# Paged attention: ScalarE issues the loads of the values and reads their page numbers; SP issues those of the keys alone

**Profile.** One profiled execution on the slowest core, in us unless ns is written; L12 is line 12 of the kernel. 1 busy time (PEld: TensorE's weight loads), 2 busy tenths in 40 slices (PEclk: granted clock), 3 DMA queues, 4 the chain that ended last, 5 costly groups with the idle time before them and its releaser, 6 DMA issues. The chain is left out here.

```text
span 3420.8 us, 60114 instructions
## 1 busy us (share of the span) xinstructions
PE 3124.2 (91%) x22058; PEld 2828.8 (83%) x22058; DVE 1241.9 (36%) x2305; ACT 975.8 (29%) x1945; POOL 930.0 (27%) x825
## 2 busy tenths in 40 slices
PE   7999998996987998688999899999795999998997
PEld 6999998996886998456888666666595999998997
DVE  6433333334207333464200123222355433333335
ACT  5333332001101112354000244434326333332002
POOL 0444442333220221022111112112072444442331
PEclk9999999998998999899999999999897999999998
DMA  6222224211111111301111499998533222214212
GB/s 223 76 75 75 75 82 148 95 56 37 31 45 51 50 38 60 124 26 43 46 50 37 127 301 296 299 305 285 189 111 102 76 75 75 75 63 171 96 58 79
DMA packets 312589, 369.96 MB, mean 108 GB/s; under 512 B 24608, under 2 KB 209388, under 8 KB 311156
## 3 DMA queue, kind: packets, MB, share of 16 engines
q1 hardware_dynamic: 301012, 352.12, 31.7%
q0 software_dynamic: 11424, 15.76, 1.7%
HBM read 321.58 MB, written 46.20 MB: 108 GB/s over the span
## 5 line engine op out<-in xcount | busy, mean ns | idle before, releaser
L798 PE MATMUL u_b<-xc_hi_f,u_w_hi 128*128 128x272 f32 x2464 | 718.5, 292 | 33.7 <-DVE br L897 13.5
L798 PE MATMUL u_b<-xc_hi_f,u_w_lo 128*128 128x272 f32 x2464 | 716.3, 291 | 0.0
L798 PE MATMUL u_b<-xc_lo_f,u_w_hi 128*128 128x272 f32 x2464 | 712.8, 289 | 0.0
L798 PEld LDWEIGHTS u_b<-xc_hi_f,u_w_hi 128*128 128x128 f32 x2464 | 467.2, 190 | 35.4 <-issue 35.3
L798 PEld LDWEIGHTS u_b<-xc_lo_f,u_w_hi 128*128 128x128 f32 x2464 | 468.2, 190 | 0.0
L798 PEld LDWEIGHTS u_b<-xc_hi_f,u_w_lo 128*128 128x128 f32 x2464 | 467.0, 190 | 0.0
L767 POOL TENSOR_TENSOR u_w_lo<-br,u_w_hi 128x512 fp32r<-128x512 f32 x231 | 299.2, 1320 | 335.5 <-ACT u_w_hi L819 335.5
L897 DVE TENSOR_TENSOR br<-br,u_b 128x272 f32<-128x272 f32 x440 | 184.5, 436 | 552.1 <-PE u_b L798 546.6
L831 ACT COPY br<-u_b 128x272 f32<-128x272 f32 x352 | 126.5, 386 | 424.6 <-PE u_b L798 423.4
L1079 DVE SCALAR_TENSOR_TENSOR br<-f_acc,br 128x1092 f32 x80 | 103.5, 1294 | 323.9 <-PE f_acc L211 323.9
L2968 PEld LDWEIGHTS d_ktp<-ident_sb,br 128*128 128x128 f32 x1024 | 117.3, 145 | 82.3 <-DMA br<-cache_fox_k 45.5
(11 more groups left out here) (441 smaller groups left out, 6335.7 us busy)
## 6 DMA issues: line engine op xcount, KB each, us to landing
br<-cache_fox_k SPq DMA_DIRECT2D x256, 256.0 KB, 5.6
br<-cache_fox_v SPq DMA_DIRECT2D x256, 256.0 KB, 6.5
hid_d<-br SPq DMA_DIRECT2D x44, 544.0 KB, 3.2
mem<-w_ffn_down SPq DMA_DIRECT2D x80, 256.0 KB, 2.9
mem<-w_out SPq DMA_DIRECT2D x24, 512.0 KB, 4.1
mem<-w_ffn_gate SPq DMA_DIRECT2D x11, 1024.0 KB, 5.6
br<-w_ffn_up SPq DMA_DIRECT2D x11, 1024.0 KB, 5.5
br<-w_ffn_gate SPq DMA_DIRECT2D x11, 1024.0 KB, 5.7
```

The costliest lines, as they stand in the source:

```text
L798: mm = nc.tensor.matmul(dst, wt[:, q, k, :], src[:, q, k, :], start=(k == 0 and x == 0 and q not in (3, 6)), stop=(k == H - 1 and x == 2), ...
```

**Starting point.**

- Time, median of 3 runs: 3419.07 us (3416.07 to 3420.74)
- Profiled execution, its own time: 3422.63 us
- Profiled execution, span of its trace: 3420.8 us
- Granted TensorE clock, mean of the span: 0.955
- PE busy: 3124.2 us (91%)
- ACT busy: 975.8 us (29%)
- DVE busy: 1241.9 us (36%)
- 1935 to 2450 us: PE / ACT / DVE busy: 473.75 / 206.15 / 137.66 of 515 us
- 1935 to 2450 us: busy share of the DMA engines, rate: 0.90, 295 GB/s

**Computes.**

```python
PAST_LEN, PAGE_SIZE, DEC_BATCH, DEC_SEQ, H_F, D_F = 4096, 128, 8, 8, 8, 64
past_k = cache_fox_k[page_table].reshape(db, past_len, H_F, D_F)
past_v = cache_fox_v[page_table].reshape(db, past_len, H_F, D_F)
# in fox_attention, for the sample group:
s = jnp.einsum('bqhd,bkhd->bhqk', qi, k) * scale + (c_q - c_k)
p = jax.nn.softmax(s, axis=-1)
o = jnp.einsum('bhqk,bkhd->bqhd', p, v)
```

**Modification.** ACT gets a function that loads the four value pages of a quad: it waits until the slots are free, then for each page reads one page number into a register and issues one transfer. It is called after the exponentials of a step (two quads after the first step, then the quad two ahead, once per quad). The loop on SP keeps the page numbers and the loads of the keys. The slots, the conditions for their reuse, and the bytes moved stay as they were.

```diff
+        quad_of = {step_of(u): u for u in range(NSEQ * NPG // QUAD)}
...
                 with sp.Fori(0, CHUNKS - 1) as c:
-                    ahead, now = pages(c + 1), pages(c)
-                    for half in range(2):
-                        for s in range(half * QUAD, (half + 1) * QUAD):
-                            sp.wait_ge(k_turned, c * CH + (s + 1))
-                            sp.dma_start(k_in[:, s, :], keys[ahead[s]].rearrange("t h d -> t (h d)")).then_inc(k_ok[s], 16)
-                        sp.wait_ge(valued, c * 8 + (4 * half + 4))
-                        for s in range(half * QUAD, (half + 1) * QUAD):
-                            sp.dma_start(v_in[:, s, :], values[now[s]].rearrange("t h d -> t (h d)")).then_inc(v_ok[s], 16)
-                final = pages(CHUNKS - 1)
-                for half in range(2):
-                    sp.wait_ge(valued, 8 * (CHUNKS - 1) + 4 * half + 4)
-                    for s in range(half * QUAD, (half + 1) * QUAD):
-                        sp.dma_start(v_in[:, s, :], values[final[s]].rearrange("t h d -> t (h d)")).then_inc(v_ok[s], 16)
+                    ahead = pages(c + 1)
+                    for s in range(CH):
+                        sp.wait_ge(k_turned, c * CH + (s + 1))
+                        sp.dma_start(k_in[:, s, :], keys[ahead[s]].rearrange("t h d -> t (h d)")).then_inc(k_ok[s], 16)
+                sp.wait_ge(valued, NSEQ * NPG)
...
             def _(act):
...
+                def load_values(u):
+
+                    if u >= 2:
+                        act.wait_ge(valued, 8 + 4 * (u - 1))
+                    for i in range(QUAD):
+                        n = u * QUAD + i
+                        page = act.value_load(g.pages[0:1, n:n + 1], min_val=0, max_val=values.shape[0] - 1)
+                        act.dma_start(v_in[:, n % CH, :], values[page].rearrange("t h d -> t (h d)")).then_inc(v_ok[n % CH], 16)
...
                         exps(k)
                         if k % PIECES == PIECES - 1:
                             end_weights(k // PIECES)
+                        if k == 0:
+                            load_values(0)
+                            load_values(1)
+                        elif k - 1 in quad_of and quad_of[k - 1] + 2 < NSEQ * NPG // QUAD:
+                            load_values(quad_of[k - 1] + 2)
```

More of the change, by code:

```diff
@@ L2878, in _ @@
                 sp.dma_start(comb[:], io["comb"]).then_inc(const, 16)
-                keys, values = io["cache_fox_k"], io["cache_fox_v"]
+                keys = io["cache_fox_k"]
                 def pages(c):
@@ L3102, in _ @@
                 act.wait_ge(half_ok, 1)
+                values = io["cache_fox_v"]
+                def load_values(u):
[5 more added lines that the diff above has]
+                        act.dma_start(v_in[:, n % CH, :], values[page].rearrange("t h d -> t (h d)")).then_inc(v_ok[n % CH], 16)
                 def place(u, i):
```

**Effect.** Run time went up by 3.1%.

The changed kernel took 3524.55 us (median of 4, 3519.51 to 3530.70) against 3418.89 us (median of 4): a ratio of 1.0306, 95% interval 1.0290 to 1.0321, slower by some 106 us.

A forecast was written before the change was run, and what follows sets the result against it. It took ACT's loads, in series before the key copies, as the bound: 3.5 + 5.6 = 9.1 us a step instead of 6.8, 143 us over 62 steps, less some overlap, taken at +136 us: 3555 us, range 3460 to 3640.

The forecast's parts named there:

- SP's issuing sets much of the pace before: In the stage's loop SP waits only about 4 us, so its issuing, page numbers included, sets much of the pace.
- Relief can give at most 30 us, PE's wait for keys: Taking value loads and half the page numbers off SP returns at most PE's 30 us of key waits after the start.
- A page costs 1.4 us on ScalarE, between 1.0 and 2.0: Register load, register work and issue on ACT after the exponentials: 1.4 us taken per page, 5.6 us for four.
- The price of 2.0 us: Upper cost of a page on ACT, where a lone page number may cost up to 1.67 us.
- the low price: At 1.0 us a page on ACT, the step is 7.5 us and the loss 45 us.
- A step becomes 3.5 us: Step with a load: 3.5 us loop without filler plus 5.6 us, 9.1 instead of 6.8 us, in 62 steps: 143 us.
- The hold is paid beyond what fits under the step: PE hides filler behind ACT's loads, but its third turn waits for ACT's first copy: 2.3 us lost per step with load.
- The other side: ACT's loads and issues run behind activations, four pages under 3 us: about 3395 us; faster by over 0.2% given 0.06.

The follow-up runs named there:

- reads alone: Kernel before, plus ScalarE reading each quad's four page numbers where the change calls its loads, issuing nothing, SP unchanged: 3419.91 us, ratio 0.9993.
- issues alone: Changed kernel with ScalarE issuing the same 256 transfers from pages 0, 1, 2, ... in order, without reading page numbers: 3404.64 us, ratio 0.9955 to before.

**Why the prediction was right.**

It forecast 3555 us (3460 to 3640), slower; measured were 3524.55 us, some 106 us slower. The main cause is the one it named: reading four page numbers and issuing four loads holds ScalarE's sequencer in front of the copies of the next quad's keys, for which PE's third turn (its third transpose of a quad) waits. PE's wait for those copies rose from 1.2 to 100.7 us. With pages 0, 1, 2, ... in place of the page numbers and the 256 transfers left on ScalarE, the kernel took 3404.6 us, 120 us less than with them; with the same instructions moved behind the first two copies, 3439.0 us, some 85 us less. The mechanism was right; where the loss falls was not foreseen, and the size is in part luck, as the fourth point says.

- *SP's issuing sets much of the pace before.* Right: with no page numbers on SP (pages in order, the loop unrolled) and nothing moved to ScalarE, the kernel took 3380.5 us, 41 us under the kernel before.
- *Relief can give at most 30 us, PE's wait for keys.* Probably too low: that run gained 41 us, though its relief is another one (all page numbers gone, the value loads still on SP). In the changed kernel the relief shows as 319.9 us in which SP waits for PE and as 18.9 us less of PE's wait for keys.
- *A page costs 1.4 us on ScalarE, between 1.0 and 2.0.* Measured 1.05 us: reads alone some 0.55 us a page, issues some 0.5 us. The low end was nearly right as a sum, but not in its parts: a lone number takes ScalarE 0.281 us where 0.527 us was taken from SP's way of reading eight numbers in one load, and smaller pieces and gaps make up for it. The price of 2.0 us does not fit the stated range: by the same terms it gives some 3710 us, above 3640; and the low price gives a loss of 43 us and not 45. The Trainium skill, "DMA: Bandwidth & Descriptors", section "Latency and other measured facts", gives about 600 ns as the floor of a `tensor_load`; the trace does not agree, with 0.281 us for one number and 0.527 for eight.
- *A step becomes 3.5 us (the loop without filler, the part of another product that PE does between the second and the third turn) + 5.6 us (four pages) = 9.1 us, against a mean of 6.8, in 62 steps.* The form was right, a loop plus the hold, and 8.1 us was the usual length. But both terms were off, in opposite ways. The hold adds 3.8 us and not 5.6. The loop without it is 4.3 us (8.11 - 3.81) and not 3.5: the 3.5 us were read from a step of the new tokens, whose scores wait for no copy of keys. That the measured step splits into 4.59 us up to the first copy and 3.52 us behind it is no match for that 3.5, since the exponentials themselves stand in the 4.59. In the mean the sum holds: the 63 steps with a load in front lasted 8.36 us against 6.94 before, 89 us of the 94 us between the first and the last exponentials. The mean hides where it falls, though. The 15 steps without filler (the new tokens and the step behind, 3.6 and 5.4 us before) became 8.3 and 11.4 us long and lost 82 us; the 56 with filler lost 12 us, since the filler covers most of the hold and their waits for late keys went away.
- *The hold is paid beyond what fits under the step.* This holds for steps with filler: reads alone and issues alone each let the copies start 2.2 to 2.3 us after the exponentials' start, and PE then waited for ScalarE only at the start and in steps without filler (14.6 and 26.3 us in all), which waits for keys that fell away made up for; the kernels took 3419.9 and 3404.6 us. Both in line did not fit even under the filler. Reading all four numbers first left hold and time as they were (4.53 us, 3525.3 us), so it is the sum that counts and not the order within it.
- *The other side: ScalarE runs register loads and issues beside its activations.* Only a little of it: with pages in order in place of the page numbers the first issue started 0.33 us after the exponentials, inside them, and the first copy still came 1.5 us late.

PE's granted clock in the stage fell from 0.95 to 0.89, and PE's busy time rose by 25 us. With pages in order on ScalarE it was 0.96 with the same work on PE, so it goes with the waits. It carries a part of the loss all the same: in the steps without filler PE stood idle for about 4 us and then ran at a granted 0.50, its lower level of 1.2 GHz, so that 16 score products took 1.94 us and not 1.07. From the first copy to the next exponentials these 15 steps took 64.0 us in all against 47.5 us before; so an estimate from these figures is some 17 us of the 106 for the lower clock, a consequence of the hold and not a cause of its own. In the steps with filler that stretch was 3.52 us, as in steps before that had no filler and waited for copies, so nothing is seen of it there.

The queue is not the cause: with the same transfers of the same pages on ScalarE's queue, but behind the first two copies, 85 of the 106 us were back. The Trainium skill says in "DMA: Bandwidth & Descriptors", section "Issuing engines are not separate DMA queues", that issuing from several engines "will only save the time on the sequencer it takes to initiate the DMA". The runs agree, with a condition: the time is saved on one sequencer and spent on another. SP could spare it, ScalarE here could not.

**What to carry to other kernels.**

When DMA issues move to an engine that also computes, ask what that engine must do next and who waits for it, not how busy it is: ScalarE was busy 40% of this stage before (206 of 515 us) and still became its pace. Count everything its sequencer does for one transfer, address reads included, and compare the hold plus the rest of the loop with the step, for each kind of step by itself: a mean step of 6.9 us hid 15 short ones in which 82 of 94 us were lost. Then look for the slot behind the instruction that others wait for: the same 4 us behind the copies, beside PE's filler, cost 18 us against the kernel before instead of 106.

**What the runs showed of the hardware.**

- Reading one number into a register and testing it took ScalarE about half of what a transfer with a page number cost its sequencer: 0.55 us of 1.05 us. Four reads and four issues, in two orders, let the copies start the same 4.5 to 4.6 us after the exponentials.
- ScalarE's sequencer can issue a transfer of fixed address while its activation runs (it began 0.33 us after the start of one of 0.51 us).
- A DMA busy share of 0.89 at 290 GB/s was not the limit of this stage: with SP relieved, and pages read in order, it moved the same bytes in 477.1 us (first turn at 1935.3, last read at 2412.4) instead of 520.4, at a share of 0.97 and 318 GB/s.
- PE's granted clock was 0.50 from 2171.2 to 2176.2 us of the changed kernel, after waits of 4.23 and 3.78 us for copies, and 1.00 from 2188.5 to 2192.1 us, after a wait of 1.11 us behind a filler.
